# Casts of expert weights moved from the token, key and gate stages into the head loop, and the stores of h moved to ScalarE's queue

**Profile.** One profiled execution on the slowest core, in us unless ns is written; L12 is line 12 of the kernel. 1 busy time (PEld: TensorE's weight loads), 2 busy tenths in 40 slices (PEclk: granted clock), 3 DMA queues, 4 the chain that ended last, 5 costly groups with the idle time before them and its releaser, 6 DMA issues.

```text
span 3556.9 us, 43577 instructions; the slowest of 8 cores (3529.7 to 3556.9 us)
## 1 busy us (share of the span) xinstructions
PE 2699.0 (76%) x14640; PEld 1328.6 (37%) x14918; DVE 1079.4 (30%) x2173; ACT 829.8 (23%) x1467; POOL 597.7 (17%) x709
## 2 busy tenths in 40 slices
PE   1899797999789888989979979891857576745530
PEld 1444343444335444444534434340433233322210
DVE  2332221455435554444441101146111111101113
ACT  2332220000015555544450000020212121211111
POOL 1000000322112212222211211000211121211103
PEclk9999999999899999999989989995978887877765
DMA  9689998999667788777757999565999999999957
GB/s 222 217 167 204 193 137 200 187 176 180 172 178 140 153 170 172 139 161 161 149 140 123 139 140 140 147 208 179 270 254 245 251 255 242 226 177 177 179 189 267
DMA packets 122581, 660.39 MB, mean 186 GB/s; under 512 B 26496, under 2 KB 35328, under 8 KB 86912
## 3 DMA queue, kind: packets, MB, share of 16 engines
q0 software_dynamic: 65904, 331.50, 57.0%
q1 hardware_dynamic: 44416, 304.06, 26.8%
q10 hardware_dynamic: 12048, 22.02, 1.8%
HBM read 1048.80 MB, written 227.87 MB: 359 GB/s over the span
## 4 chain that ended last, share of the span: by engine, by line
PE 58%; DMA 21%; another core or an unknown queue 8%; DVE 4%; issue 4%; ACT 2%; POOL 1%; POOLq 1%; SPq 0%; DVEq 0%; ACTq 0%
DMA e_Xg<-h_scr,s_gidx 9%; PE pb L800 6%; PE pb L1689 5%; PE pb L274 5%; PE pb L1094 5%; PE pb L707 5%; PE pb L487 4%; PE pb L267 4%; PE pb L475 4%; PE pb L760 3%; PE pb L1677 3%; PE pb L750 3%; PE pb L1110 3%; DMA a_xst<-xs 2%
## 5 line engine op out<-in xcount | busy, mean ns | idle before, releaser
L861 ACT ACTIVATE h_PT<-pb 128x512 bf16<-128x512 f32 (+2 forms) x544 | 246.8, 530 | 24.9 <-PE pb L750 17.0
L267 PE MATMUL pb<-h_hTg,a_WK 128*128 128x512 bf16 x1000 | 225.9, 385 | 21.2 <-DVE h_hTg L351 14.4
L1664 PE MATMUL pb<-s_ident,e_Xg 128*128 128x128 bf16 x752 | 64.2, 254 | 229.9 <-DMA e_Xg<-h_scr,s_gidx 229.9
L274 PE MATMUL pb<-a_WV,h_hTg 128*128 128x512 bf16 x1000 | 223.4, 381 | 4.1 <-DVE s_kms L365 2.5
L800 PE MATMUL pb<-w_WR,h_hTg 128*128 128x512 bf16 x999 | 225.0, 379 | 1.3
L949 DVE TENSOR_TENSOR h_PT<-h_PT,h_M 128x512 bf16<-128x512 bf16 (+1 forms) x480 | 190.0, 398 | 100.9 <-ACT h_PT L861 80.0
L760 PE MATMUL pb<-h_V,h_PT 128*128 128x129 bf16 x1824 | 201.3, 231 | 14.4 <-DVE h_PT L949 5.9
L487 PE MATMUL pb<-b_hg,b_KRb 128*128 128x512 bf16 x753 | 180.8, 394 | 40.9 <-DMA b_hg<-h_scr 21.1
L750 PE MATMUL pb<-h_QT,h_KT 128*128 128x512 bf16 (+2 forms) x504 | 189.6, 389 | 19.1 <-ACT h_PT L861 15.1
L475 PE MATMUL pb<-w_WR,h_hTg 128*128 128x512 bf16 x753 | 173.3, 382 | 17.1 <-POOLq L147 16.3
L1748 DVE TENSOR_TENSOR e_actb<-pb,e_silt 128x512 bf16<-128x512 f32 x47 | 32.5, 691 | 495.1 <-PE pb L1689 495.1
(11 more groups left out here) (264 smaller groups left out, 3719.7 us busy)
## 6 DMA issues: line engine op xcount, KB each, us to landing
wp_scr<-weg POOLq DMA_DIRECT2D x96, 512.0 KB, 25.1
wp_scr<-weu POOLq DMA_DIRECT2D x96, 512.0 KB, 27.9
s_Wo<-wp_scr SPq DMA_DIRECT2D x24, 2048.0 KB, 27.3
s_WS<-wp_scr SPq DMA_DIRECT2D x22, 2048.0 KB, 23.8
h_hTg<-wed POOLq DMA_DIRECT2D x16, 2048.0 KB, 46.1
s_WS<-wed POOLq DMA_DIRECT2D x15, 2048.0 KB, 40.5
a_xst<-xs SPq DMA_DIRECT2D x28, 1024.0 KB, 27.1
w_WR<-wown POOLq DMA_DIRECT2D x8, 3584.0 KB, 36.3
```

The costliest lines, as they stand in the source:

```text
L267: mm = pe.matmul(pb[b][:, :], lhsT=WK[:, i, c, :], rhs=hTg[g % 2][:, c, :], start=(c == 0), stop=(c == 15))
L274: mm = pe.matmul(pb[b][:, :], lhsT=hTg[g % 2][:, c, tl * 128:(tl + 1) * 128], rhs=WV[:, n, c, :], start=(c == 0), stop=(c == 15))
L861: act.activation(out=PT[n % 4][:, 0:w], in_=pb[b][:, 0:w], func=AF.Exp, scale=SCALE).then_inc(taken[b], 1)
```

**Starting point.**

| what | value |
|---|---|
| time, median of three runs | 3804.26 us (3540.37 to 3828.18) |
| profiled execution, its own time | 3558.48 us |
| profiled execution, span of the slowest core | 3556.9 us |
| spans of all cores | 3529.7 to 3556.9 us |
| TensorE matmuls busy | 2699.0 us, 76% of the span |
| VectorE, ScalarE, GpSimd busy | 30%, 23%, 17% |
| moved by transfer engines | 660.39 MB, mean 186 GB/s |

**Computes.**

```python
h = rmsnorm(x, norm_mix_w[l])
mq, mk, mv, rq, rk, rv, rg, ga, gr = jnp.split(h @ w_in[l], split_points, axis=-1)
o_a = moba_attention(to_heads(mq, 8), to_heads(mk, 8), to_heads(mv, 8))
q_r = rotary(to_heads(rq, 8), pos)
k_r = rotary(to_heads(rk, 8), pos) * (HEAD_DIM_RET_QK ** -0.5)
y_r = head_group_norm(retention(q_r, k_r, to_heads(rv, 8))).astype(x.dtype) * ret_gn_w[l]
y_r = jax.nn.silu(rg) * y_r
mix = jax.nn.sigmoid(ga) * (o_a @ w_branch_moba[l]) + jax.nn.sigmoid(gr) * (y_r @ w_branch_ret[l])
x = x + mix @ w_out[l]
h = rmsnorm(x, norm_ffn_w[l]).reshape(B * S, D)
for e in range(N_EXPERTS):           # top-2 experts of the top group, by comb
    act = jax.nn.silu(h @ w_gate[e]) * (h @ w_up[e])
    y = y + comb[:, e:e + 1] * (act @ w_down[e])
x = x + y.reshape(B, S, D)
```

**Change tried.** The stores of h leave SyncE's program and its queue. ScalarE issues them instead, in `square(t)`, for the tile two before, after waiting for its h. ScalarE waits for the last of them at the end of the stage.

The 192 casts stay; their places move. Tokens: one cast a tile in groups 1 to 6 (24) in place of two a tile in groups 2 to 6 (40). Keys: two and one in turn (30) in place of two (40). Heads: two in place of one at each second tile of the swish gate (64 for 32), and four in place of three for each half of the attention, seven times over (56 for 42). Gates: two and one in turn over 12 blocks (18) in place of three (38).

```diff
--- before.py
+++ after.py
@@ -226,13 +226,8 @@
             for t in range(4, 7):
                 load(t)
             for t in range(NT):
-                if t < NPT:
-                    sp.wait_ge(hb_done, t + 1)
-                    sp.dma_start(out=h_scr[t], in_=hb[t % 4][:, :]).then_inc(h_store[t % 4], 16)
                 if 7 <= t + 3 < NT:
                     load(t + 3)
-            for i in range(4):
-                sp.wait_ge(h_store[i], 16 * (NPT // 4))
 
             full(sp, ("V", 6, 3, 1))
             sp.wait_ge(hT_store[0], 64)
@@ -294,6 +289,9 @@
                 act.wait_ge(ssq, t + 1)
                 act.activation(out=st[:, 2 * j:2 * j + 1], in_=st[:, 2 * j:2 * j + 1], func=AF.Sqrt, scale=1.0 / D,
                                bias=RMS_EPS).then_inc(rms, 1)
+                if 2 <= t < NPT + 2:
+                    act.wait_ge(hb_done, t - 1)
+                    act.dma_start(out=h_scr[t - 2], in_=hb[(t - 2) % 4][:, :]).then_inc(h_store[(t - 2) % 4], 16)
 
             def turned(t):
                 g, tl = divmod(t, 4)
@@ -330,6 +328,8 @@
                             square(t + 4)
             for s in range(2):
                 act.wait_ge(k_store[s], 16 * NG)
+            for i in range(4):
+                act.wait_ge(h_store[i], 16 * (NPT // 4))
 
         def dve_tokens(dve):
             def scale(t):
@@ -396,8 +396,8 @@
                 for tl in range(4):
                     for n in range(2):
                         taken_by(pool, ("V", g, tl, n))
-                    if 2 <= g < NG - 1:
-                        precast(pool, 2)
+                    if 1 <= g < NG - 1:
+                        precast(pool, 1)
                 pool.dma_start(out=v_scr[:, :, 516 * g:516 * (g + 1)].rearrange("h p s -> p h s"),
                                in_=Vs[g % 2][:, :, :, :].rearrange("p h t d -> p h (t d)")).then_inc(v_store[g % 2], 16)
             for i in range(2):
@@ -548,7 +548,7 @@
                     pool.tensor_tensor(out=KRb[g % 2][:, tl, 512 * n:512 * n + 512], in0=t1[r][:, :], in1=t2[r][:, :],
                                        op=ALU.add).then_inc(kr_added, 1)
                 if g < NPG - 1:
-                    precast(pool, 2)
+                    precast(pool, 2 - tl % 2)
             full(pool, ("KB", NPG - 1, 3, 1))
             pool.dma_start(out=WR[:, 0:14336], in_=wown[0]).then_inc(wo_load, 16)
 
@@ -1037,13 +1037,13 @@
                     pool.tensor_tensor(out=SGo[:, t, :], in0=sil[t % 2][:, :], in1=gnwB[:, h * 256:(h + 1) * 256],
                                        op=ALU.mult).then_inc(sgo_done, 1)
                     if t % 2 == 0:
-                        precast(pool, 1)
+                        precast(pool, 2)
                 full(pool, ("RS", h, 7))
                 full(pool, ("R0", h))
                 if h + 1 < NH:
                     pool.dma_start(out=WR[:, 0:14336], in_=wown[h + 1]).then_inc(wo_load, 16)
                     for P in range(2):
-                        for n in (0, 12, 24):
+                        for n in (0, 6, 12, 18):
                             full(pool, ("S", h, P, n))
                             precast(pool, 1)
 
@@ -1150,8 +1150,8 @@
             for fc in range(16):
                 if fc >= 1 and fc + 2 < 16:
                     load(fc + 2)
-                if 1 <= fc < 14:
-                    precast(pool, 3)
+                if 1 <= fc < 13:
+                    precast(pool, 2 if fc % 2 else 1)
                 if fc in (6, 8):
                     i = fc // 2 - 3
                     pool.dma_start(out=Wo[i][:, :, :].rearrange("p c n -> p (c n)"), in_=wout[i]).then_inc(wout_load[i], 16)
```

**Forecast.** The prediction took the transfer engines, not TensorE, to bound the kernel where the change acts. From 3557 us it took off 32 (tokens), 10 (keys) and 14 (gates) and added 24 (heads): 3525 us, in 3460 to 3595.

**Effect.** Slower: a run takes 2.9% more time than it did.

The changed kernel is slower. Its time is 1.0291 times that of the kernel before, 95% interval [1.0238, 1.0344]; its profiled execution took 3634.59 us, where that of before took 3558.48 us. The listed medians (3804.14 us of five runs, 3634.59 to 3898.53) hold executions in which one die ran disturbed; the ratio leaves those out. The forecast was 3525 us, a little faster, in a range of 3460 to 3595.

A forecast was written before the change was run, and what follows sets the result against it.

The forecast's parts named there:

- the sum of transfers in a head: Head stage: about six more casts a head, 19 us of transfers in 103 us that are 0.79 busy, so about 0.97.
- late loads: Head stage: TensorE idles only 10% there, so late loads show directly; 3 us a head, 24 us lost.
- slack: Head stage: slack hides most of the lateness of the next head's weights and the masks, leaving 3 us a head.
- the transfers at risk: Head stage: four new casts a head stand ahead of the next weights (36.3 us to landing) and beside the masks (12.6 us).
- way to the slower side: Masks and weights each late by most of 19 us, 12 us a head; tokens give back only 30 us; near 3600 us.
- The order: Head stage, rival raised after the traces: four more casts a head ahead of weights and beside masks make both late; no chance given.
- The gains: Tokens 32 us (16 casts fewer, stores of h moved), keys 10 us (10 fewer), gates 14 us (20 fewer).
- the loads' side: Token stage: stores of h leave the queue of the x loads, which then start sooner; counted within the 32 us gain.

**Why the prediction was wrong.**

**The main cause.** The head stage was given more transfers than its time holds. Each cast in DRAM writes 512 KB of bf16; with 46 of them moved in, to 120, the stage went from 841 to 982 us, and the sixteen transfer engines were 0.97 busy in it. With those 120 casts at the same places but half as wide, it took 837 us, at a share of 0.80. That is the number that shows it: the stage became bound by what its transfers carry. With four of the eight casts ahead of the weights moved behind them it still took 975 us, and with 88 casts in all it took 843 us, at a share of 0.90.

**The step that failed is the sum of transfers in a head.** The prediction took a cast for 3.2 us of all sixteen engines (GpSimd's whole queue: 57.0% of 3556.9 us over 331.5 MB). It added six of them, 19 us, to a head of 103 us at a share of 0.79, read 0.97, full but fitting, and so took 3 us a head for late loads, 24 us in all, with slack hiding the rest. The stage grew by 141 us, nearly 18 us a head. Its transfers took 0.97 x 982.5 = 953 us, 119 us a head; the prediction's sum is 81 + 19 = 100. That its share of 0.97 is also the measured one is luck: it was forecast for a head of 103 us and measured over one of 123, which had grown until its transfers fitted.

**Why the sum was too small.** The price of a cast was right at the place where it was added, and didn't stay. The packets of the casts can be picked out of the trace (4,096 bytes on GpSimd's queue, 128 to a cast). Summed, and divided by sixteen engines, they give:

| stretch, its share of transfers | casts | us busy in all | us a cast | us a packet |
|---|---|---|---|---|
| heads, kernel before, 0.76 | 74 | 243 | 3.3 | 0.41 |
| heads, 88 casts, 0.90 | 88 | 352 | 4.0 | 0.50 |
| heads, changed kernel, 0.97 | 120 | 527 | 4.4 | 0.55 |
| keys, kernel before, 0.87 | 40 | 164 | 4.1 | 0.51 |
| gates, kernel before, 0.88 | 38 | 160 | 4.2 | 0.53 |

So of some 315 us of transfers added to the head stage, 151 are the 46 casts at the old 3.3 us, which the prediction had (46 x 3.2 = 147). 133 are the longer packets of all 120 casts, and 31 the longer packets of weights, masks and the rest. GpSimd's queue also carries loads of weights, but that it mixes kinds did little: the weights of the heads took 7.1 us a MB in the kernel before and the casts 6.3. Two checks do without packets. From 88 to 120 casts the stage grew by 131.5 us, 4.1 us each, already more than 3.2. And the difference of shares gives 6.8 us for each cast moved (953 - 639 over 46), 6.4 in the gates and 6.1 in the keys; but it gives 8.6 from 74 to 88 casts and 4.7 between 120 whole and 120 half casts (per whole cast), so it isn't a price either. The busy time isn't the work alone: in a head stage left untouched, with only the stores of h moved, the share was 0.73 to 0.85 over the cores, in one window of 841.7 us. Whether packets get longer because the engines are shared or because the DRAM behind them is near a limit of its own (the two pages count 359 and 351 GB/s read and written there, over the span), no run here separates.

**What the kernel before could have said.** Its key and gate stages show casts at 4.1 and 4.2 us. By estimate 120 of those and the 394 us of its other transfers in the head stage are 886 to 898 us, in a stage of 841: it can't fit, and the stage must grow by 45 us at the least. That is a floor; the measured transfers were 953 us. In a stretch whose transfers don't fit, slack hides nothing: TensorE waits for whatever comes last.

**What came last.** TensorE waited 69.3 us for the next head's weights, none before, and 58.6 us for masked probabilities, 5.9 before. That the masks and the weights were named as the transfers at risk was right. The 32 KB store of the mask took 17.4 us in the median, 4.1 before, though the casts are in another queue. It stands in SyncE's queue right behind a store of 512 KB, whose 16.5 us (4.4 before) it waits out. The Trainium skill says in DMA: Bandwidth & Descriptors, Queues, rings and completion order, that each transfer engine goes round between the queues that have work for it, a packet from each. The trace agrees: while the 16 packets that each engine has of the 512 KB store ran, 16 to 19 packets of casts ran on it as well, about one for one. In the kernel before hardly any cast was under way at that point, fewer than one packet an engine, and the store was through in 4.4 us. The prediction's way to the slower side also went by lateness, 12 us a head and 3600 us at the end; it came near the outcome, but with the transfers still fitting into the head.

**The order was a weaker rival, and fell.** Four more casts a head ahead of the weights, with the total of before, cost 19 us in the head stage and 0.43% of the whole, [0.27%, 0.60%]. With the total of the changed kernel, taking them away from there saved 8 us: the wait for weights fell from 69.3 to 36.9 us, and that for the masks rose from 58.6 to 83.1.

**The gains were forecast right in sum, not in each term.** The prediction took 32 us from the tokens, 10 from the keys and 14 from the gates, 56 us; it got 25.9, 13.9 and 27.3, 67.1 us. The tokens were taken somewhat too high and the gates at half of what they gave: TensorE there was 391.5 us busy of 425.2 before, and now works at 0.99 of the full clock and almost without a wait.

**The stores of h were counted as a part of the gain, and are a small loss.** By themselves they made the kernel 0.95% slower, [0.61%, 1.29%]. The loads of x landed sooner, as forecast, in 16.9 us in place of 27.1, but VectorE then waited 117.8 us for the stores, 6.0 before. The prediction counted the loads' side alone. The Trainium skill states in DMA: Bandwidth & Descriptors, Issuing engines are not separate DMA queues, that transfers of the scalar, sync and gpsimd engines "will ultimately run on the same 16 DMA engines and interleave with each other, regardless of the engine that started them". The run agrees as far as it goes: with the stores in another queue the loads landed sooner, and no time was gained. The casts moved with the stores left where they were gave 1.0261, [1.0178, 1.0345], and a token stage of 586 us beside 588, so the token stage's gain is that of its 16 casts.

**What to carry to other kernels.**

Before moving background transfers into a stage, price one of them in a stretch that is as full as the stage is going to be. The same cast took 3.3 us of the engines at a share of 0.76 and 4.4 at 0.97, and the kernel before had 4.1 and 4.2 in stages at 0.87 and 0.88. Then ask whether the sum fits in the stage's length, and only after that which load comes late: here 14 casts more cost 2 us, at a share of 0.90, and the next 32 cost 131. When a stage's transfers exceed its length, their order mostly chooses which wait shows.

**What the runs showed of the hardware.**

A transfer's busy time grows with the load beside it. A cast from DRAM to DRAM, 512 KB of bf16 written, kept the sixteen engines busy for 3.3 us at a share of 0.76, 4.0 at 0.90 and 4.4 at 0.97; half as wide, it took 2.3 us. The head stage was full at 156 GB/s and a share of 0.97, while the experts' stage moves 228 GB/s at 0.93: GB/s counts what lands, and says little on how full the engines are. That the casts read twice the bytes that they write, and both in DRAM, is a likely reason; a cast against a plain copy was not tried.

A small store behind a larger one in a busy time takes the larger one's time: 32 KB landed after 17.4 us, behind 512 KB with 16.5, while on each engine about one packet of casts ran for each of the larger store's.

Idle gaps cost TensorE a little more than their length. After 10.6 us without a matmul the granted clock was 0.50 for the first 4.5 us, and over the head stage it was 0.87 in place of 0.92; the same 5,048 matmuls kept TensorE busy for 771 us, 749 us in the run with 88 casts in the heads.
